# Two transformer blocks with a mixture of experts: the experts' outputs are added in DRAM by the scatter

## The chip, the cores and the metric

The kernel runs on one core of a Trainium2 chip, in fp32. The metric is the device time of one execution in microseconds; the time before is 1733.12 us, the median of three runs (1729.29 to 1733.12).

## The reference

512 tokens of width 1024 go through a first block (a hybrid mixer, then a mixture of experts) and a second block (attention and gating branches). The change lies where the first block ends and the second begins:

```
h = rmsnorm(x, norm2_g)
logits = h @ w_router + b_router                  # 32 experts
top_vals, top_idx = top_k(logits, 4)
top_gates = softmax(top_vals)
for expert e, its tokens xb:
    gate, up = xb @ w_gate[e] + b_gate[e], xb @ w_up[e] + b_up[e]
    y = (glu(gate) * (clip(up) + 1)) @ w_down[e] + b_down[e]
x2 = x + sum over a token's 4 experts of top_gates * y
x  = rmsnorm(x2, normf_g)
h3 = rmsnorm(x, norm_g_2); proj = h3 @ w_in_2     # second block; its v comes first
```

## The kernel before

The kernel is written for the five engines by hand. Each engine's program is in the order of the code, and semaphores tie them together; there is no scheduler. Weights are fp32 and are split in two parts, a high one (ACT, line 1079, into one of five places WH) and a low one (DVE, line 1428), so that three matmuls on line 555 give a product of fp32 accuracy. A weight piece is 1 MB. SP loads it (line 490) into one of ten landing places while the experts run, as soon as PE has finished with the piece that was there.

In the expert stage POOL first writes the lists: for each of 128 slots of an expert, which token stands there. 16 scatters write them to `listd`, one load brings them back (line 2093), and ACT's and PE's work on the first three experts doesn't need them, as DVE works out their rows directly (`dst0`, `tok0`, line 1751). For each expert POOL gathers the rows of its tokens from `h2d` (line 2083). `h2d` is stored by ACT's queue as the norm is ready (line 1201), and ACT and DVE wait for the last of it (`s_h2`). PE turns the rows (line 797), multiplies with gate, up and down (12 pieces of weights), ACT copies the result out of PSUM into `ys` (line 1265), and POOL scatters it (line 2104) to `yd` in DRAM, which has one row for each of the 4 x 512 pairs of token and expert. Slots that hold no token are left out by the scatter. Experts come by size, even places with up to 128 tokens, odd ones with up to 64.

The join is `sync_second`, `tensor_join`, `scalar_join` and `vector_join`, over four groups j of 128 tokens. SP waits for all scatters, for PE's last expert (`s_mm`, `s_tl`), and loads the four rows of each token from `yd` (lines 539 and 541). PE multiplies the down biases by the gates (`tensor_down_bias`) and DVE adds them to X (line 1815). `tensor_combine(j)` multiplies three of the four rows by diagonal matrices of the gates, which POOL makes (line 2144), and sums them in PSUM; DVE adds the fourth by itself (line 1825) and then the sum (line 1828). Then both norms: times the gain (line 1832), squares by ACT (lines 1307, 1312), the last multiplication (line 1840). PE turns the result (line 587), ACT keeps the high part and DVE the low part (line 1446), and the first product of the second block, `tensor_v2`, can run on that group. Code for experts with more tokens than slots (`further_...`) is a branch that is jumped over when there are none.

Of the kernel before, what the change touches and what calls it, by code (L numbers as in the profile page):

```python
# [30 lines left out]
NI = 3  # L31
# [43 lines left out]
def program(nc, x, norm1_g, w_in, ig_b, fg_b, conv_w, head_norm_g, pool_w, pool_scale, w_out, norm2_g,  # L75
# [189 lines left out]
    hot = reg("hot", [128, 4, 128], F16, 63)  # L265
    w1 = reg("w1", [128, 4, D], F32, 0)
# [12 lines left out]
    dg = [reg(f"dg{i}", [128, K, 128], F32, 80 + 2 * i) for i in range(2)]  # L279
# [111 lines left out]
    yk = [[reg(f"yk{i}{k}", [128, 2, D], F32, 32 + 16 * i + 4 * k) for k in (0, 2)] for i in range(2)]  # L391
    yk.append([by_rows(ring[1 + i]) for i in range(2)])
    yk.append(yk[0])

# [19 lines left out]
    s_yk = [sem(f"outputs_{j}_landed") for j in range(4)]  # L414
# [24 lines left out]
    s_dg, s_cb, s_cr, s_gain, s_sq, s_eps = (sem(n) for n in ("weight_diagonals", "combined", "x2_ready", "x2_times_gain", "x2_squared", "epsilon_spread"))  # L439
    s_bm, s_br = sem("down_biases"), sem("down_biases_added")  # L440
# [22 lines left out]
    turn_banks = [(4, 7), (5, 6), (4, 7), (5, 6)]  # L463
    out_banks = [0, 1, 3]
# [31 lines left out]
    def sync_experts():  # L496
        for p in range(8):
            load(n_g[0, p])
        S.wait_ge(s_sig, 1)
# [82 lines left out]
    def turn(j, src, bank_read):  # L582
        for half in range(2):
            b = turn_banks[j][half]
# [353 lines left out]
    def tensor_combine(j):  # L938
        i = j % 2
        if j >= 2:  # L940
            P.wait_ge(s_cr, j - 1)
        else:
            P.wait_ge(s_br, j + 1)
        P.wait_ge(s_dg, j + 1)
        if j:
            P.wait_ge(s_yk[j], 32)
        for k in range(K - 1):
            if j == 0:
                P.wait_ge(s_x[k], 32)
            for hf in range(2):  # L950
                last = mm(PS[:, 2 * i + hf, :], dg[i][:, k], yk[j][k // 2][:, k % 2, 512 * hf:512 * hf + 512], k == 0, k == K - 2)
        last.then_inc(s_cb, 1)

    def tensor_turn3(j):
        P.wait_ge(s_norm, 9 + j)
        if j == 0:
            P.wait_ge(s_br, 4)
        turn(j, HG[j % 2], lambda half: P.wait_ge(s_tall_lo, 8 + 2 * (j - 2) + half + 1) if j >= 2 else None)

    def tensor_v2(c):  # L960
        mul = by_token(h3, l3)
        P.wait_ge(s_tall_lo, 8 + 2 * c + 2)
        P.wait_ge(s_cr, 3 if c < 2 else 4)
# [3 lines left out]
    def tensor_join():  # L967
        for j in range(4):
            tensor_down_bias(j)
        tensor_combine(0)  # L970
        tensor_combine(1)
        tensor_turn3(0)
        tensor_combine(2)
        tensor_turn3(1)
        tensor_combine(3)
        tensor_turn3(2)
        tensor_v2(0)
        tensor_turn3(3)
        for c in range(1, 4):
            tensor_v2(c)  # L980
# [107 lines left out]
    def keep_turned(j, first, o_all):  # L1088

        for half in range(2):  # L1090
            A.wait_ge(s_turn, first + half + 1)
            pv = PS[:, turn_banks[j][half], :].rearrange("p (k t) -> p k t", k=4)
# [1057 lines left out]
    whole = 1  # L2150
# [216 lines left out]
```

## Time and profile before

| What | Value |
|---|---|
| Median of 3 runs | 1733.12 us (1729.29 to 1733.12) |
| Profiled execution | 1728.2 us, span 1726.7 us |
| PE, DVE, ACT, POOL busy | 95%, 78%, 69%, 14% of the span |
| Expert stage, from first to last `ys` | 307.9 to 1286.0 us |
| HBM read and written | 482.20 and 21.41 MB |

The profile is of one execution. Its busy shares are averages over stages: in the expert stage PE, DVE and the transfers are all over nine tenths busy, and in the second block PE alone is. The join, about 1286 to 1336 us, is the one place where PE waits for a chain of small steps.

### The profile page before, as it was taken

Reading aid. Unit: us, or ns where it says so; the run is one execution under the profiler, and the core shown is the slowest. Engines: PE = TensorE matmul, PEld = TensorE weight load, DVE = VectorE, ACT = ScalarE, POOL = GpSimd, SP = SyncE. Lnnn points to the kernel's source line nnn. Section 1 sums busy time; section 2 is a strip of 40 time slices with the busy share of each in tenths; the row PEclk is TensorE's granted clock in tenths of the full one; section 3 lists DMA queues with packets and bytes.
Section 4 is the critical chain, followed back from the end, with each engine's and each line's share of the span. In section 5 each row is a group of like instructions: output and inputs, shape, how many; then the busy total and the mean of one; then the engine's idle time right before and its main releaser. Section 6 shows DMA issues by size and latency. Waiting matters only on the chain.

```text
span 1726.7 us, 19499 instructions
## 1 busy us (share of the span) xinstructions
PE 1635.4 (95%) x7513; PEld 1311.9 (76%) x7513; DVE 1353.2 (78%) x1039; ACT 1192.7 (69%) x931; POOL 243.7 (14%) x173
## 2 busy tenths in 40 slices
PE   6999987999999999999999999999978999999998
PEld 5877866877787787787787787787754877778886
DVE  4576697999999999999999999999958325865343
ACT  4344366888888888888889889889853256664232
POOL 1402037131120110110210211211010000000000
PEclk9999988999999999999999999999989999999999
DMA  8312377999999999999999999999946321213221
GB/s 286 132 49 74 106 262 282 394 420 416 415 414 407 403 417 412 403 417 411 400 414 411 404 414 409 404 407 413 394 170 266 99 72 49 74 56 113 90 78 49
DMA packets 96622, 488.03 MB, mean 283 GB/s; under 512 B 14648, under 2 KB 16368, under 8 KB 46608
## 3 DMA queue, kind: packets, MB, share of 16 engines
q1 hardware_dynamic: 81696, 462.64, 67.5%
q0 software_dynamic: 10624, 18.35, 2.9%
q10 hardware_dynamic: 4208, 5.77, 1.0%
q8 instruction: 61, 1.00, 0.2%
q14 instruction: 33, 0.27, 0.0%
HBM read 482.20 MB, written 21.41 MB: 292 GB/s over the span
## 4 chain that ended last, share of the span: by engine, by line
PE 74%; DVE 14%; ACT 7%; issue 4%; DMA 1%; ACTq 0%; SPq 0%; DVEq 0%
PE PS L555 65%; ACT WH L1079 5%; DVE low L1428 4%; DVE WL L1428 4%; PE PS L797 3%; PE PS L1014 1%; DVE eu L1769 1%; DVE eu L1774 1%; PE PS L1026 1%; PE PS L811 1%; DVE hl L1760 1%; PE PS L667 0%; DMA h2d<-HV 0%; PE PS L1007 0%; DMA ring<-in_w_in_dram 0%
## 5 line engine op out<-in xcount | busy, mean ns | idle before, releaser
L1079 ACT ACTIVATE WH<-land 128x2048 fp32r<-128x2048 f32 x210 | 396.5, 1912 | 141.7 <-PE PS L555 141.1
L1079 ACT ACTIVATE WH<-ring 128x2048 fp32r<-128x2048 f32 x218 | 411.7, 1912 | 90.0 <-PE PS L555 83.7
L1428 DVE TENSOR_TENSOR low<-ring,WH 128x2048 fp32r<-128x2048 f32 x194 | 437.2, 2286 | 22.5 <-ACT WH L1079 21.5
L1428 DVE TENSOR_TENSOR WL<-land,WH 128x2048 fp32r<-128x2048 f32 x190 | 427.7, 2286 | 23.6 <-ACT WH L1079 22.9
L555 PE MATMUL PS<-WH,xh 128*128 128x512 f32 x512 | 161.0, 396 | 3.9 <-DVE low L1428 3.1
L2104 POOL DMA_INDIRECT yd<-ys,lists x29 | 46.8, 1615 | 773.7 <-ACT ys L1265 773.7
L555 PE MATMUL PS<-WH,hh 128*128 128x512 f32 x512 | 149.1, 393 | 1.5 <-DVE hh L1758 1.5
L555 PE MATMUL PS<-WH,xs 128*128 128x512 f32 x512 | 143.9, 404 | 1.7 <-DVE xs L1758 1.7
L555 PE MATMUL PS<-WH,xl 128*128 128x512 f32 x512 | 137.2, 390 | 0.0
L1428 DVE TENSOR_TENSOR WL<-ring,WH 128x2048 fp32r<-128x2048 f32 x24 | 54.8, 2289 | 98.8 <-ACT WH L1079 98.8
L555 PEld LDWEIGHTS PS<-WH,xs 128*128 128x128 f32 x512 | 98.0, 194 | 21.9 <-issue 2.1
L555 PEld LDWEIGHTS PS<-WH,hh 128*128 128x128 f32 x512 | 96.7, 189 | 22.1 <-ACT hh L1221 1.9
L555 PE MATMUL PS<-h,WH 128*128 128x512 f32 x288 | 113.4, 394 | 0.0
L555 PE MATMUL PS<-l,WH 128*128 128x512 f32 x288 | 112.2, 389 | 0.0
L555 PEld LDWEIGHTS PS<-WH,xl 128*128 128x128 f32 x512 | 96.0, 188 | 20.7 <-DVE xl L1760 0.2
L555 PEld LDWEIGHTS PS<-WH,xh 128*128 128x128 f32 x512 | 93.8, 189 | 22.4 <-DVE low L1428 3.9
L2083 POOL DMA_INDIRECT xg<-h2d,lists x29 | 84.8, 2926 | 13.2 <-issue 8.5
L1428 DVE TENSOR_TENSOR low<-land,WH 128x2048 fp32r<-128x2048 f32 x20 | 45.7, 2288 | 49.3 <-ACT WH L1079 49.3
L555 PE MATMUL PS<-low,hh 128*128 128x512 f32 x284 | 83.3, 397 | 0.0
L555 PE MATMUL PS<-WL,xh 128*128 128x512 f32 x264 | 81.7, 391 | 0.0
L555 PE MATMUL PS<-WH,hl 128*128 128x512 f32 x256 | 69.7, 394 | 9.3 <-DVE hl L1760 9.3
L555 PE MATMUL PS<-low,xh 128*128 128x512 f32 x248 | 76.8, 391 | 0.0
(430 smaller groups left out, 2989.6 us busy)
## 6 DMA issues: line engine op xcount, KB each, us to landing
land<-in_w_up_dram SPq DMA_DIRECT2D x71, 1024.0 KB, 8.1
ring<-in_w_down_dram SPq DMA_DIRECT2D x71, 1024.0 KB, 8.7
ring<-in_w_gate_dram SPq DMA_DIRECT2D x66, 1024.0 KB, 8.4
land<-in_w_gate_dram SPq DMA_DIRECT2D x62, 1024.0 KB, 8.5
ring<-in_w_up_dram SPq DMA_DIRECT2D x57, 1024.0 KB, 8.0
land<-in_w_down_dram SPq DMA_DIRECT2D x57, 1024.0 KB, 8.3
ring<-in_w_in_dram SPq DMA_DIRECT2D x19, 1024.0 KB, 11.4
land<-in_w_in_dram SPq DMA_DIRECT2D x13, 1024.0 KB, 5.2
```

The lines of the kernel that those rows point to most:

```text
L555: return P.matmul(ps, a, b, start=start, stop=stop)
L797: last = P.transpose(PS[:, 6 + k // 4, 128 * (k % 4):128 * (k % 4) + 128], pairs_[:, k // 2, k % 2], ident)
L811: last = P.matmul(PS[:, b0 + hf, :], foldw, lows[:, hf], start=False, stop=True, skip_group_check=True)
L1014: last = P.matmul(flat[:, OFF[i] + 128 * (i2 - i):OFF[i] + 512 - 128 * i], tri[:, 0 if i2 == i else 1], part[:, OFF[i2]:OFF[i2] + 512 - 12 ...
L1026: last = P.matmul(flat[:, OFF[i]:OFF[i] + 512 - 128 * i], kT[r0:r0 + 64, ch, 128 * i:128 * i + 128], nq[r0:r0 + 64, ch, 128 * i:512], star ...
L1079: A.activation(WH[buf[n]], lands[spot[n]], ACT.Copy).then_inc(s_hi, 1)
L1428: V.tensor_tensor(WLn[n], lands[spot[n]], WH[buf[n]].bitcast(F32), SUB).then_inc(s_lo, 1)
L1760: V.tensor_tensor(lo, PS[:, 6:8, :].rearrange("p h (k t) -> p (h k) t", k=4), hi.bitcast(F32), SUB).then_inc(s_tl, 1)
L1769: V.tensor_scalar(eu, PS[:, 2:4, :], 7.0, -7.0, MIN, MAX).then_inc(s_eu, 1)
L1774: V.scalar_tensor_tensor(eu, eu, 1.0, eg, ADD, MUL).then_inc(s_eh, 1)
L2083: G.indirect_dma_start(xg[i], None, h2d, bass.IndirectOffsetOnAxis(rows, 0), bounds_check=T - 1, oob_is_err=False).then_inc(s_xg[i], 16)
L2104: G.indirect_dma_start(yd, bass.IndirectOffsetOnAxis(dst0[:, e:e + 1] if e < NI else lists[:, e, 0:1], 0), ys[e % 2].rearrange("p h f -> p ...
```

## The change

`yd` goes. In its place stands `accd`, one row of 1024 for each of 512 tokens. SP stores x into it at the start of the expert stage. The lists carry a token's number and its gate, so ACT multiplies the expert's output by the gate as it copies it out of PSUM, and the scatter adds (`compute_op=ADD`) to the token's row. Each scatter waits for the one before, since two of them can hold the same token. ACT waits for the lists at the first expert. The join loads four tiles of sums, 0.5 MB each, adds the biases, and works in a new order: two groups are normed before the first is turned, and each group has PSUM banks of its own. POOL has no work in the join.

```diff
     def sync_experts():
         for p in range(8):
             load(n_g[0, p])
+        for j in range(4):
+            S.wait_ge(s_x1, 2 * j + 2)
+            S.dma_start(accv[j], X[:, j]).then_inc(s_acc, 16)
         S.wait_ge(s_sig, 1)
...
     def sync_second():
         S.wait_ge(s_y[0], 8 * E)
         S.wait_ge(s_y[1], 8 * E)
-        S.wait_ge(s_mm, done[second])
-        S.wait_ge(s_tl, 2 * E)
         for j in range(4):
-            if j == 2:
-                S.wait_ge(s_hi, second)
-                S.wait_ge(s_lo, second)
-            if j == 3:
-                S.wait_ge(s_cr, 1)
-            for k in range(K if j == 0 else 0):
-                S.dma_start(yk[0][k // 2][:, k % 2], yv[0][:, k]).then_inc(s_x[k], 16)
-            for k in (0, 1) if j else ():
-                S.dma_start(yk[j][k], yv[j][:, 2 * k:2 * k + 2]).then_inc(s_yk[j], 16)
-        S.wait_ge(s_cr, 3)
+            S.dma_start(X[:, j], accv[j]).then_inc(s_sum_in[j], 16)
         for n in range(second + NS, NP):
             load(n)
...
-    def tensor_combine(j):
...
     def tensor_join():
         for j in range(4):
             tensor_down_bias(j)
-        tensor_combine(0)
-        tensor_combine(1)
         tensor_turn3(0)
-        tensor_combine(2)
         tensor_turn3(1)
-        tensor_combine(3)
+        tensor_v2(0)
         tensor_turn3(2)
-        tensor_v2(0)
+        tensor_v2(1)
         tensor_turn3(3)
-        for c in range(1, 4):
-            tensor_v2(c)
+        tensor_v2(2)
+        tensor_v2(3)
...
-        A.activation(ys[e % 2], PS[:, 4:6, :], ACT.Copy).then_inc(s_ys, 1)
+        if e == 0:
+            A.wait_ge(s_small, 416)
+        A.activation(ys[e % 2], PS[:, 4:6, :], ACT.Copy, scale=lists[:, e, 1:2].bitcast(F32)).then_inc(s_ys, 1)
...
-        for j in range(4):
-            squares(j)
+        squares(0)
+        squares(1)
+        keep_turned(0, 16, h3, join_banks)
+        keep_turned(1, 18, h3, join_banks)
+        squares(2)
+        keep_turned(2, 20, h3, join_banks)
+        squares(3)
...
     def vector_slots():
         step = lambda o: o.then_inc(dv.sem, dv.one())
         step(V.tensor_scalar(ri, P1, -1.0, None, ADD))
+        V.wait_ge(s_ek, 1)
+        step(V.reciprocal(sm, sm))
...
+        V.tensor_tensor(GK, GK, sm.unsqueeze(2).broadcast_to([128, 4, 4]), MUL).then_inc(s_gk, 1)
...
-        step(V.tensor_scalar(chosen[:, :, :, 1], chosen[:, :, :, 0], 2, None, ALU.arith_shift_right))
+        step(V.tensor_scalar(chosen[:, :, :, 0], chosen[:, :, :, 0], 2, None, ALU.arith_shift_right))
+        V.wait_ge(s_gk, 1)
+        step(V.tensor_copy(chosen[:, :, :, 1].bitcast(F32), GK))
...
-        for j in range(4):
-            V.wait_ge(s_bm, j + 1)
-            V.tensor_tensor(X[:, j], PS[:, 2 * j:2 * j + 2, :].rearrange("p b f -> p (b f)"), X[:, j], ADD).then_inc(s_br, 1)
         V.wait_ge(s_gf, 32)
 
         def combined(j):
             i = j % 2
-            if j:
-                V.wait_ge(s_yk[j], 32)
-            else:
-                V.wait_ge(s_x[K - 1], 32)
-            V.wait_ge(s_br, j + 1)
-            V.scalar_tensor_tensor(X[:, j], yk[j][1][:, 1], GK[:, j, K - 1:K], X[:, j], MUL, ADD).then_inc(dv.sem, dv.one())
-            V.wait_ge(dv.sem, dv.n)
-            V.wait_ge(s_cb, j + 1)
-            V.tensor_tensor(X[:, j], PS[:, 2 * i:2 * i + 2, :].rearrange("p b f -> p (b f)"), X[:, j], ADD).then_inc(s_cr, 1)
+            V.wait_ge(s_bm, j + 1)
+            V.wait_ge(s_sum_in[j], 16)
+            V.tensor_tensor(X[:, j], PS[:, 2 * j:2 * j + 2, :].rearrange("p b f -> p (b f)"), X[:, j], ADD).then_inc(s_cr, 1)
...
         combined(0)
+        combined(1)
         twice_normed(0)
-        combined(1)
-        low_turned(0, 16, h3, l3)
         twice_normed(1)
+        low_turned(0, 16, h3, l3, join_banks)
         combined(2)
...
     def gpsimd_scatter(e):
         G.wait_ge(s_ys, e + 1)
-        G.indirect_dma_start(yd, bass.IndirectOffsetOnAxis(dst0[:, e:e + 1] if e < NI else lists[:, e, 0:1], 0), ys[e % 2].rearrange("p h f -> p (h f)"), None,
-                             bounds_check=T * K - 1, oob_is_err=False).then_inc(s_y[e % 2], 16)
+        if e:
+            G.wait_ge(s_y[(e - 1) % 2], 16 * ((e - 1) // 2 + 1))
+        else:
+            G.wait_ge(s_acc, 64)
+        G.indirect_dma_start(accd, bass.IndirectOffsetOnAxis(tok0[:, e:e + 1] if e < NI else lists[:, e, 0:1], 0), ys[e % 2].rearrange("p h f -> p (h f)"),
+                             None, bounds_check=T - 1, oob_is_err=False, compute_op=ADD).then_inc(s_y[e % 2], 16)
```

On PE, the join before reads as follows, after the biases and up to the first matmul of v2. `yk` and `ring` hold rows of `yd`, `dg` the diagonals, `HG` the normed group that is turned:

```order
L555 MATMUL PS<-bd,GtT 128x512 x8
L555 MATMUL PS<-yk_268,dg_222 128x512 x4
L555 MATMUL PS<-yk_269,dg_222 128x512 x2
L555 MATMUL PS<-yk_270,dg_223 128x512 x4
L555 MATMUL PS<-yk_271,dg_223 128x512 x2
L587 MATMUL PS<-C,HG_220 128x128 x8
L555 MATMUL PS<-ring_52,dg_222 128x512 x4
L555 MATMUL PS<-ring_53,dg_222 128x512 x2
L587 MATMUL PS<-C,HG_221 128x128 x8
L555 MATMUL PS<-yk_268,dg_223 128x512 x4
L555 MATMUL PS<-yk_269,dg_223 128x512 x2
L587 MATMUL PS<-C,HG_220 128x128 x8
```

The same place after the change, from the biases to the start of v2 0:

```order
L546 MATMUL PS<-bd,GtT 128x512 x8
L578 MATMUL PS<-C,HG_223 128x128 x8
L578 MATMUL PS<-C,HG_224 128x128 x8
L546 MATMUL PS<-WH_56,h_226 128x512
L546 MATMUL PS<-WL_61,h_226 128x512
L546 MATMUL PS<-WH_56,l_227 128x512
L546 MATMUL PS<-WH_56,h_226 128x512
```

Four blocks of six matmuls are gone, and v2 follows the turn of the second group where it followed that of the third.

On DVE, the join before, from the four adds of the biases on (`l` is the low half of a turned group):

```order
L1815 TENSOR_TENSOR X<-PS,X 128x1024 x4
L1825 SCALAR_TENSOR_TENSOR X<-yk_269,GK,X 128x1024
L1828 TENSOR_TENSOR X<-PS,X 128x1024
L1832 TENSOR_TENSOR HG_220<-X,GF 128x1024
L1834 TENSOR_SCALAR st<-st 128x1
L1434 RECIPROCAL st<-st 128x1
L1840 SCALAR_TENSOR_TENSOR HG_220<-HG_220,st,G_219 128x1024
L1825 SCALAR_TENSOR_TENSOR X<-yk_271,GK,X 128x1024
L1828 TENSOR_TENSOR X<-PS,X 128x1024
L1832 TENSOR_TENSOR HG_221<-X,GF 128x1024
L1834 TENSOR_SCALAR st<-st 128x1
L1446 TENSOR_TENSOR l_226<-PS,h_225 128x4x128 x2
```

And after the change, from the first add on:

```order
L1792 TENSOR_TENSOR X<-PS,X 128x1024
L1796 TENSOR_TENSOR HG_223<-X,GF 128x1024
L1798 TENSOR_SCALAR st<-st 128x1
L1792 TENSOR_TENSOR X<-PS,X 128x1024
L1796 TENSOR_TENSOR HG_224<-X,GF 128x1024
L1798 TENSOR_SCALAR st<-st 128x1
L1407 RECIPROCAL st<-st 128x1
L1804 SCALAR_TENSOR_TENSOR HG_223<-HG_223,st,G_222 128x1024
L1407 RECIPROCAL st<-st 128x1
L1804 SCALAR_TENSOR_TENSOR HG_224<-HG_224,st,G_222 128x1024
L1419 TENSOR_TENSOR l_227<-PS,h_226 128x4x128 x2
L1792 TENSOR_TENSOR X<-PS,X 128x1024
```

The adds of the biases and the fourth rows are gone, and both gains stand ahead of the first norm, the low half of group 0 behind the second.

## Rows read from the trace of the kernel before

**Rows 1.** The page's part 4: shares of the chain by line
```profile
PE PS L555 65%; ACT WH L1079 5%; DVE low L1428 4%; DVE WL L1428 4%; PE PS L797 3%; PE PS L1014 1%; DVE eu L1769 1%; DVE eu L1774 1%; PE PS L1026 1%; PE PS L811 1%; DVE hl L1760 1%; PE PS L667 0%; DMA h2d<-HV 0%; PE PS L1007 0%; DMA ring<-in_w_in_dram 0%
```

**Rows 2.** Waits, 400 to 1200 us: who for whom, total, times, longest
```profile
ACT WH L1079 <- PE PS L555: 87.7, 105, 1.6
```

**Rows 3.** One line each: count, ns min/median/max, first and last start
```profile
L1265 ACT ACTIVATE ys<-PS x32: 1005/1010/1024, 307.9 to 1286.0; 128x1024 f32<-128x1024 f32 x32
...
L1254 ACT ACTIVATE eg<-PS,C x32: 1095/1104/1118, 250.0 to 1255.7; 128x1024 f32<-128x1024 f32 x32
```

**Rows 4.** Windows: length; PE, PEld, DVE, ACT, POOL; clock, DMA, GB/s
```profile
400.00:1180.00 780.00, 752.07 (x3479) 615.35 (x3477) 748.18 (x391) 685.69 (x452) 114.98 (x50) 0.99 1.01 410
724.00:764.00 40.00, 38.26 (x172) 31.47 (x171) 39.31 (x22) 35.60 (x24) 9.37 (x4) 0.96 1.01 422
```

**Rows 5.** Transfers: share of POOL's queue, then issues, KB, us to landing
```profile
q0 software_dynamic: 10624, 18.35, 2.9%
...
land<-in_w_in_dram SPq DMA_DIRECT2D x13, 1024.0 KB, 5.2
...
yk<-yd SPq DMA_DIRECT2D x4, 512.0 KB, 5.4
...
yd<-ys,lists POOLq DMA_INDIRECT x29, 8.5
```

**Rows 6.** Transfers into ring, 400 to 1200 us
```profile
DMA to landing us min/median/max: 5.6/8.4/12.9
```

**Rows 7.** Timeline, join: start, us, engine, line, operation, [idle before]
```profile
1286.28 11.51 PE L555 MATMUL PS<-bd,GtT 32*128 32x512 f32 x16 [0.42 <-issue]
...
1287.75 0.97 POOL L2104 DMA_INDIRECT yd<-ys,lists  x1 [18.05 <-ACT ys L1265]
...
1293.60 1.77 SPq L539 DMA_DIRECT2D yk<-yd  x4
...
1298.28 4.61 DVE L1815 TENSOR_TENSOR X<-PS,X 128x1024 f32<-128x1024 f32 x4
...
1299.55 6.84 PE L555 MATMUL PS<-yk,dg 128*128 128x512 f32 x12 [1.76 <-DVE X L1815]
...
1306.50 1.22 DVE L1828 TENSOR_TENSOR X<-PS,X 128x1024 f32<-128x1024 f32 x1 [2.42 <-PE PS L555]
...
1307.75 1.06 ACT L1307 ACTIVATE JK<-X 128x1024 f32<-128x1024 f32 x1 [12.52 <-DVE X L1828]
...
1307.75 1.23 DVE L1832 TENSOR_TENSOR HG<-X,GF 128x1024 f32<-128x1024 f32 x1
...
1310.72 1.28 DVE L1840 SCALAR_TENSOR_TENSOR HG<-HG,st,G 128x1024 f32<-128x1024 f32 x1
...
1312.06 1.09 PE L587 MATMUL PS<-C,HG 128*128 128x128 f32 x8
...
1316.16 1.29 DVE L1446 TENSOR_TENSOR l<-PS,h 128x512 fp32r<-128x512 f32 x2 [0.33 <-ACT h L1093]
```

**Rows 8.** Chain behind the join: start us, us, what
```profile
1335.62 38.12 PE PS L555 x168
```

**Rows 9.** Windows about the first combining matmul, columns as above
```profile
1296.00:1300.00 4.00, 2.24 (x4) 0.67 (x3) 4.00 (x4) 0.00 (x0) 0.00 (x0) 0.50 0.98 380
1304.00:1308.00 4.00, 3.59 (x9) 1.44 (x8) 1.55 (x3) 0.25 (x1) 1.04 (x1) 1.00 1.00 422
```

**Rows 10.** Timeline: a small DVE operation, POOL's gather behind the lists
```profile
245.60 0.17 DVE L1787 RECIPROCAL sm<-sm 128x4 f32<-128x4 f32 x1
...
301.86 2.18 POOL L2083 DMA_INDIRECT xg<-h2d,lists  x1 [4.62 <-DMA lists<-listd]
```

**Rows 11.** Timeline: SP's loads, the last store of h2d, ACT's wait
```profile
207.15 6.32 SPq L490 DMA_DIRECT2D land<-in_w_up_dram  x3
...
217.48 0.33 ACTq L1201 DMA_DIRECT2D h2d<-HV  x1
...
225.12 3.71 ACT L1079 ACTIVATE WH<-ring 128x2048 fp32r<-128x2048 f32 x2 [1.95 <-DMA h2d<-HV]
```

More of the change, by code:

```diff
@@ L278, in program @@
     HG = [reg(f"HG{i}", [128, D], F32, 72 + 4 * i) for i in range(2)]
-    dg = [reg(f"dg{i}", [128, K, 128], F32, 80 + 2 * i) for i in range(2)]
     JK3 = place("JK3", [128, D], F32, B3)
@@ L463, in program @@
     turn_banks = [(4, 7), (5, 6), (4, 7), (5, 6)]
+    join_banks = [(2 * j, 2 * j + 1) for j in range(4)]
     out_banks = [0, 1, 3]
@@ L580, in project, with turn @@
                 unit(n0 + kh, kh, c, npc, mul)
-    def turn(j, src, bank_read):
+    def turn(j, src, bank_read, banks=turn_banks):
         for half in range(2):
-            b = turn_banks[j][half]
+            b = banks[j][half]
             bank_read(half)
@@ L936, in tensor_down_bias @@
         last.then_inc(s_bm, 1)
-    def tensor_combine(j):
-        i = j % 2
-        if j >= 2:
-            P.wait_ge(s_cr, j - 1)
-        else:
-            P.wait_ge(s_br, j + 1)
-        P.wait_ge(s_dg, j + 1)
-        if j:
[L946 to L952, printed above, removed]
     def tensor_turn3(j):
         P.wait_ge(s_norm, 9 + j)
-        if j == 0:
-            P.wait_ge(s_br, 4)
-        turn(j, HG[j % 2], lambda half: P.wait_ge(s_tall_lo, 8 + 2 * (j - 2) + half + 1) if j >= 2 else None)
+        turn(j, HG[j % 2], lambda half: None, join_banks)
     def tensor_v2(c):
@@ L1439, in normed, with low_turned @@
         return V.scalar_tensor_tensor(o, X[:, j], st[:, col:col + 1], g, MUL, MUL)
-    def low_turned(j, first, hi, lo):
+    def low_turned(j, first, hi, lo, banks=turn_banks):
         for half in range(2):
             V.wait_ge(s_tall, first + half + 1)
-            pv = PS[:, turn_banks[j][half], :].rearrange("p (k t) -> p k t", k=4)
+            pv = PS[:, banks[j][half], :].rearrange("p (k t) -> p k t", k=4)
             o = (slice(None), slice(4 * half, 4 * half + 4), slice(128 * j, 128 * j + 128))
@@ L1785, in vector_experts @@
         vector_further_count()
-        V.wait_ge(s_ek, 1)
-        V.reciprocal(sm, sm).then_inc(dv.sem, dv.one())
-        V.wait_ge(dv.sem, dv.n)
-        V.tensor_tensor(GK, GK, sm.unsqueeze(2).broadcast_to([128, 4, 4]), MUL).then_inc(s_gk, 1)
-        V.wait_ge(s_gk, 1)
         spread_out(Gt, GK).then_inc(s_sp, 1)
@@ L2079, in gpsimd_gather @@
         G.wait_ge(s_ix, min(e + 1, NI))
-        rows = tok0[:, e:e + 1] if e < NI else lists[:, e, 1:2]
+        rows = tok0[:, e:e + 1] if e < NI else lists[:, e, 0:1]
         if e >= 2:
@@ L2150, in program @@
     whole = 1
-    for name, count in (("pick", 9), ("index", 1), ("slots", 4), ("ask", 1), ("turn", 1), ("turned", 1), ("bias", 1), ("load0", 32),
+    for name, count in (("pick", 14), ("index", 1), ("slots", 5), ("ask", 1), ("turn", 1), ("turned", 1), ("bias", 1), ("load0", 32),
                         ("mul0", 1), ("load1", 32), ("mul1", 1), ("gate", 1), ("sigmoid", 1), ("glu", 3), ("turn_mid", 1),
@@ L2205, in further_vector @@
         V.scalar_tensor_tensor(di, PS[:, 4, 0:1], -1.0, vi, ADD, ADD).then_inc(s_step, 1)
-        V.wait_ge(s_step, it * whole + (order["slots"] + 2))
+        V.tensor_copy(gs, PS[:, 5, 0:1]).then_inc(s_step, 1)
+        V.wait_ge(s_step, it * whole + (order["slots"] + 3))
         V.tensor_scalar(ti, di, 2, None, ALU.arith_shift_right).then_inc(s_step, 1)
```

60 lines of the change are left out of this document (24 added, 36 removed).

## Prediction

> **What bounds the kernel now.** I read the page's chain first [rows 1]: two thirds of the span is PE's matmuls on line 555, the rest mostly the conversions of weights by ACT and DVE. Then the waits of the expert stage, 400 to 1200 us [rows 2]: the longest by far beside POOL's idle ones is ACT's 87.7 us for PE, and no engine waits for a load of weights. So the 32 experts (ys is written 32 times, 307.9 to 1286.0 us, 31.6 us apart [rows 3]) run at PE's pace. But the windows [rows 4] show the transfers close behind: 410 GB/s over 400 to 1180 us, 422 over the 40 us from 724, where the queue never runs dry, with dips elsewhere, where SP has no free place to load into. I take 422 as what the 16 engines can move here, so 2.8% of the stage, 27.5 us of 978, is spare. Loads land in 8.4 us at the median and 12.9 at worst [rows 6]; a quiet one takes 5.2 [rows 5]. A load is issued when PE frees one of ten places and is read when PE is five pieces further; 12 pieces in 31.6 us make that 13.2 us (estimate). The margin is 4.8 us at the median and nearly nothing for the worst.
>
> The second limit is the join [rows 7]. PE's 24 combining matmuls come in four groups (the first, 6.84 us, is shown), between which DVE and ACT norm one group of tokens after the other. From 1335.62 us on PE runs 168 matmuls without a gap, 38.12 us, 0.227 each [rows 8]; three quarters of v2 (72 matmuls, 16.3 us) are still in it, so v2 ends at 1352.0. What follows hangs on PE, so a gain there is carried to the end.
>
> **The change, part by part, in the join.** Removed: 8 MB of loads of yd, the 24 matmuls, POOL's four diagonals, DVE's four adds of the fourth row of each token; the four adds of the biases merge with the adds of the sums. SP no longer waits for PE and waits for the scatters alone.
>
> New course, worked from [rows 7]. The last scatter is issued at 1287.75; before, SP was let go at 1293.60, 5.8 us later. The add must also fetch the old row; no row shows that. From below it is free, from above it doubles the landing (+5.8). I take +1.5, since the engines are idle and each has some four rows: 1295.1. Four loads of 512 KB follow; such loads of yk took 5.4 us at the median [rows 5], and I take 4.8 for the first: X of group 0 is there at 1300. DVE is free at 1298.3, when the old adds began. Add 1.22 and gain 1.23 for group 0, the same for group 1: 1304.9. ACT squares each group twice (1.06 and some 0.2 to read the sum out): 1301.2 to 1304.0 with the root of group 0, first square of group 1 at 1305.3, on which DVE's epsilon waits, its root at 1306.8. So DVE's last multiplication (1.28 behind a small reciprocal) ends at 1306.9 for group 0 and at 1308.4 for group 1. PE turns group 0 (1.09), DVE keeps its low half (1.29): v2's first quarter could start at 1309.8. From there PE has 4 x 24 matmuls at 0.227 (5.45 each) and two turns of 1.09 between them; groups 2 and 3 are normed beside v2 0 and v2 1. The end is 1309.8 + 21.8 + 2.2 + 0.1 = 1333.9.
>
> The clock takes some back. In 1296 to 1300 PE had a granted clock of 0.50 after a gap, with 1.00 back in 1304 to 1308, some 4 us after the combining matmuls began [rows 9]. In the new order PE idles from 1297.8 to 1306.9, and then has only turns. The turns at 0.5 cost 2.2 us each, so v2 0 starts at 1311.3; 4 us of it at half clock cost 2 us more. The end is then 1337.4, and the join gains 1352.0 - 1337.4 = 14.6 us. Bounds: no loss of clock and an immediate add give 19.6; a doubled landing (4.3 us more than I take) and 8 us at half clock (about 2 us more) give 8.
>
> **In the expert stage.** The scatters now read as well: 512 tokens x 4 rows of 4 KB, 8.4 MB more. POOL's queue moved 18.35 MB, gathers and scatters almost all, in 2.9% of the engines' span [rows 5], 50.1 us: 2.73 us per MB. One more row-time per added row is 22.9 us of all engines. From below the add costs nothing; one extra row-time fits into the 27.5 us spare; two are 45.8, 18 beyond it; if an engine stood still for each row as long as the last scatter took to land (5.8 us [rows 7]), 128 rows per engine would be 742 us. I take one row-time, by the nearest row, POOL's queue. It fits on the average and not quite everywhere: per pair of experts it is 1.4 us, and the worst load had no margin, so between 0 and 16 x 1.4 = 23 us can show. I take 4 us, since the median load has 4.8 to give and the queue empties once in each pair.
>
> The Trainium skill, "Collectives: The Full Stack", section on the bandwidth ceiling, says that an adding transfer is slower because it needs two source reads on one ring, and halves the rate, not because of the addition. No row here shows it; by itself it gives the same one row-time, 22.9 us, and says nothing on reads of HBM that come back late.
>
> POOL now waits for the scatter before; it was issued some 31 us earlier and lands in 8.5 [rows 5], so nothing waits. Behind it in POOL's queue stands the next gather, which is issued ahead of need. ys is reused two experts later, over 60 us on. ACT's ys with a scale from memory: the like form, eg with a bias from memory, takes 1104 ns against 1010 [rows 3]; 32 x 0.094 = 3.0 us on an engine busy 88% of the stage, on the chain about a tenth of the time: 0.3. From below it is nothing.
>
> **At the start of the stage.** DVE gets a copy of 16 elements and has a reciprocal and a product ahead of the slots instead of behind them: three times 0.17 [rows 10], 0.5 us before POOL can write the lists. The new wait of ACT is covered: the lists are there at 301.86 [rows 10], ys 0 is written at 307.9 [rows 3]; behind ACT's ys stand the conversions of weights, so a slip of over 6 us would stop PE too.
>
> SP now stores x, 2 MB, after its loads for expert 0. It is idle then: the third load is issued by 213.5, and SP goes on to wait for the order of the experts. But ACT waits until 225.12 for h2d, whose last part was issued at 217.48 [rows 11], and the first gather hangs on it. 2 MB more at 422 GB/s are 5.0 us of the engines. If the two queues share evenly, h2d is hardly later, as a load of 1 MB stood beside it before too. Bounds 0 and 5.0; I take 1.5.
>
> The Trainium skill, "DMA: Bandwidth & Descriptors", "Queues, rings and completion order", says that an engine goes round between its queues packet by packet. By that rule h2d gets every other turn whatever stands in SP's queue, and the term would be near 0; strictly in order of issue it would be 5.
>
> **Sum.** -14.6 + 4.0 + 0.3 + 0.5 + 1.5 = -8.3 us. The span 1726.7 becomes 1718.4; the profiled execution took 1728.2, 1.5 more than its span, so 1719.9. The median of the runs is 1733.12, 4.9 above that; with the same distance the new median is 1724.8, say 1725.
>
> **Rivals.**
> 1. The transfers become the bound of the expert stage (slower). The place is the 16 engines between 310 and 1286 us. For it: 422 of 422 GB/s most of the time, and the worst load without margin. Against it: no wait for a load in 800 us, and a spare 2.8%. It decides from the point at which an added row costs more than 1.2 row-times above the plain one (27.5 / 22.9), and eats the whole rest of the gain (12.3 us) from 1.7. At 3 extra row-times: 68.7 - 27.5 = 41 us, 37 more than I count, 1762.
> 2. The gain of the join is mostly spent (no change). The last scatter lands in twice the time and the clock stays low for 8 us: the gain is 8 instead of 14.6, and 1731.4 follows; with the h2d term at 5.0 too it is 1735. For it: the clock of 0.50 lasted from before 1296 past 1300. Against: the engines are idle at 1288.
> 3. The add is free in the shadow of the weights and the clock comes back at once: -19.6 + 0.5 + 0.3, 1714. For it: the median margin of 4.8 us.
>
> **How the numbers follow.** The forecast (1718 to 1731) has 0.45, rival 1 0.25, rival 2 0.15, rival 3 0.15. A measurement tells 0.3%, 5.2 us, from no change: faster is below 1727.9, slower above 1738.3. Faster: rival 3 and four fifths of the forecast, 0.51. Slower: rival 1 and a little of rival 2, 0.29. Same: 0.20. Eight in ten lie between 1712 and 1752, which takes in two extra row-times (1739) and leaves out the far end of rival 1.
>
> **What would show it.** In the profile after: PE's first v2 matmul near 1311 minus what the stage shifts, and v2's end 14 to 15 us earlier against the last ys. ACT's waits in 400 to 1200 us must still name PE; if they name loads of ring or land, and PE's idle time grows, rival 1 is right. The distance of ys 0 and ys 31 (978.1 us before) gives the stage's price; the landing of the scatters beside 8.5 and of the last beside 5.8 gives the add's. The wait for h2d shows the term at the start. The forecast is wrong if the 978.1 grows by more than 12 us, or if the first sum lands later than 15 us after the last ys.

## The result, and the profile after

| | before | changed | |
|---|---|---|---|
| median of 4 runs each, us | 1731.50 (1729.29 to 1733.12) | 1710.26 (1709.16 to 1713.16) | ratio 0.9882, 95% interval 0.9870 to 0.9895 |
| profiled execution, us | 1728.20 | 1710.51 | |
| its span, us | 1726.7 | 1709.2 | -17.5 |

The change makes the kernel 21 us faster, 1.2%. The forecast was 1725 with a range of 1712 to 1752: the sign was right, the time lies below the range. The nearest of my four cases was rival 3, 1714.

I split both spans at marks that both traces have: the first and the last copy of ys, the first addition of sums to X in the join ("X0"), the first and the 96th product of v2. The before and after columns are differences of starts read from the timelines; the last column is worked from the forecast's own steps.

| us | before | after | forecast |
|---|---|---|---|
| start of the span to ys 0 | 307.95 | 309.94 (+2.0) | +2.0 |
| ys 0 to ys 31 | 978.00 | 978.21 (+0.2) | +4.3 |
| ys 31 to the 96th product of v2 | 65.63 | 46.03 (-19.6) | -14.6 |
| from there to the end | 375.10 | 375.01 (-0.1) | 0 |
| sum | | -17.5 | -8.3 |

**The expert stage.** Four views of the changed kernel, 400 to 1200 us: the window, ACT's waits, the copies of ys, and how long a load into ring takes to land (the last line of that answer).

```profile
400.00:1180.00 780.00, 752.66 (x3481) 616.46 (x3480) 748.02 (x391) 687.02 (x451) 112.65 (x49) 0.99 1.01 410
```

```profile
ACT WH L1048 <- PE PS L546: 87.1, 107, 1.7
```

```profile
L1236 ACT ACTIVATE ys<-PS,lists x32: 1091/1102/1113, 309.9 to 1288.1; 128x1024 f32<-128x1024 f32 x32
...
DMA to landing us min/median/max: 5.5/9.9/11.9
```

```profile
DMA to landing us min/median/max: 6.8/9.7/13.7
```

The window is that of before within a tenth of a percent [rows 4], and ACT still waits for PE alone, 87.1 us against 87.7 [rows 2]. What changed is beneath: loads take 9.7 us at the median instead of 8.4 and 13.7 at worst instead of 12.9 [rows 6], scatters 9.9 instead of 8.5 [rows 5], and POOL's queue holds the engines for a larger share, with the same packets and bytes:

```profile
q0 software_dynamic: 10624, 18.35, 4.2%
```

4.2% of 1709.2 us less 2.9% of 1726.7 is 22 us, where the forecast had 22.9. So the price of the adding was sized right in the engines' time; no time of the kernel was paid for it. The share is the time that packets took. It is no measure of idle time that was filled: over 400 to 1180 us the DMA share reads 1.01 before [rows 4] and after.

**The join.** The timeline of the changed kernel, rows in the columns of [rows 7].

```profile
1288.15 1.11 ACT L1236 ACTIVATE ys<-PS,lists 128x1024 f32<-128x1024 f32 x1 [0.89 <-PE PS L802]
...
1288.49 12.11 PE L546 MATMUL PS<-bd,GtT 32*128 32x512 f32 x16 [0.44 <-issue]
...
1290.02 1.55 POOL L2072 DMA_INDIRECT accd<-ys,lists  x1 [17.30 <-ACT ys L1236]
...
1293.92 2.29 DVE L1401 TENSOR_TENSOR WL<-ring,WH 128x2048 fp32r<-128x2048 f32 x1 [16.84 <-ACT WH L1048]
...
1296.13 4.49 DVE L1401 TENSOR_TENSOR low<-land,WH 128x2048 fp32r<-128x2048 f32 x2
...
1296.58 1.84 SPq L533 DMA_DIRECT2D X<-accd  x4
...
1300.53 1.22 DVE L1792 TENSOR_TENSOR X<-PS,X 128x1024 f32<-128x1024 f32 x1
...
1307.19 3.67 PE L578 MATMUL PS<-C,HG 128*128 128x128 f32 x16 [6.59 <-DVE HG L1804]
...
1310.57 0.63 PE L546 MATMUL PS<-WH,h 128*128 128x512 f32 x1
...
1311.04 0.40 PE L546 MATMUL PS<-WL,h 128*128 128x512 f32 x1
```

SP is let go 6.6 us after the last scatter was issued (5.8 before). The first sum is issued for at 1296.58 and its X0 stands at 1300.53, 3.95 later. DVE's three conversions of weights end at 1296.13 + 4.49 = 1300.62 (neighbouring rows overlap by a tenth), so the sums and DVE become ready at the same moment. X0 shows no wait at all: such a row names neither of them. From 1307.19 two turns run at half clock, 1.84 us each in this row, and v2 starts at 1310.57. The chain ends the join without a gap, in turns of v2's quarters and turns of blocks:

```profile
1310.87 5.56 PE PS L546 x24
1316.42 0.87 PE PS L578 x8
1317.30 5.49 PE PS L546 x24
1322.79 0.87 PE PS L578 x8
1323.66 21.56 PE PS L546 x95
```

Granted clock, 1292 to 1296 us and then 1300 to 1312, where PE does next to nothing until 1307:

```profile
1292.00:1296.00 4.00, 4.00 (x6) 1.53 (x5) 2.08 (x1) 4.00 (x4) 0.00 (x0) 0.50 0.66 145
...
1300.00:1304.00 4.00, 0.60 (x1) 0.00 (x0) 3.97 (x5) 2.10 (x3) 0.00 (x0) 0.50 1.02 413
1304.00:1308.00 4.00, 0.81 (x4) 0.81 (x5) 3.81 (x7) 2.97 (x8) 0.00 (x0) 0.50 1.05 394
1308.00:1312.00 4.00, 4.00 (x20) 3.68 (x19) 3.48 (x5) 2.71 (x5) 0.00 (x0) 0.64 0.87 323
```

The first of these rows shows PE busy throughout, with the bias rows, and yet at 0.50. The low clock doesn't begin in the gap: it begins at 1290.4, 1.9 us after the bias rows do, and those 12 us of products on 32 partitions don't end it.

**The start.** SP's stores of x and what ACT waits for, in the columns of [rows 11]:

```profile
214.28 3.02 SPq L500 DMA_DIRECT2D accd<-X  x4
...
218.26 0.33 ACTq L1170 DMA_DIRECT2D h2d<-HV  x1
...
227.90 3.71 ACT L1048 ACTIVATE WH<-ring 128x2048 fp32r<-128x2048 f32 x2 [3.99 <-DMA h2d<-HV]
...
230.66 1.09 POOL L2047 DMA_INDIRECT xg<-h2d,tok  x1 [7.04 <-DVE tok L1731]
```

From the issue of h2d to the end of the wait it is 9.6 us instead of 7.6 [rows 11].

### The profile page after: what moved, and what is told of

It is laid out like the page before. It is cut to its first block, busy times and chain, and to the rows that moved or that the text cites. A ratio compares the mean times of both kernels' runs of the same rounds, so it can differ in the third digit from the quotient of the medians.

```text
span 1709.2 us, 19409 instructions
## 1 busy us (share of the span) xinstructions
PE 1615.4 (95%) x7465; PEld 1304.9 (76%) x7465; DVE 1343.9 (79%) x1032; ACT 1196.1 (70%) x931; POOL 238.7 (14%) x169
## 3 DMA queue, kind: packets, MB, share of 16 engines
q1 hardware_dynamic: 81408, 458.45, 67.0%
## 4 chain that ended last, share of the span: by engine, by line
PE 75%; DVE 13%; ACT 7%; issue 4%; DMA 1%; ACTq 0%; SPq 0%; DVEq 0%
PE PS L546 66%; ACT WH L1048 5%; DVE low L1401 4%; DVE WL L1401 4%; PE PS L788 3%; PE PS L983 1%; DVE eu L1747 1%; DVE eu L1752 1%; PE PS L995 1%; PE PS L802 1%; PE PS L578 1%; DVE hl L1738 1%; DMA h2d<-HV 1%; PE PS L658 0%; PE PS L976 0%
## 5 line engine op out<-in xcount | busy, mean ns | idle before, releaser
L1401 DVE TENSOR_TENSOR WL<-land,WH 128x2048 fp32r<-128x2048 f32 x190 | 427.7, 2286 | 23.5 <-ACT WH L1048 22.9
L2072 POOL DMA_INDIRECT accd<-ys,lists x29 | 61.2, 2109 | 774.3 <-ACT ys L1236 774.3
L546 PE MATMUL PS<-WL,xs 128*128 128x512 f32 x268 | 74.6, 410 | 0.0
```

The source lines that it names most:

```text
L546: return P.matmul(ps, a, b, start=start, stop=stop)
L1401: V.tensor_tensor(WLn[n], lands[spot[n]], WH[buf[n]].bitcast(F32), SUB).then_inc(s_lo, 1)
L2072: G.indirect_dma_start(accd, bass.IndirectOffsetOnAxis(tok0[:, e:e + 1] if e < NI else lists[:, e, 0:1], 0), ys[e % 2].rearrange("p h f -> ...
```

## Experiments

All start from the changed kernel, with one thing rewritten in a branch that these inputs never enter. Besides the median of each I give its marks, counted from the last copy of ys as above.

**The control.**

> The changed kernel itself, as the control for the runs beside it (it only reads the count again inside a branch that isn't taken). Expected 1710 to 1713 us, some 20 below the kernel before; from the last ys to the end of v2 46.4 us, from ys 0 to ys 31 978 us. If the gain of 20 were an accident of the first runs, it would lie near 1718 instead.

Measured: 1710.63 us (1709.69 to 1714.97), ratio to before 0.9876 (0.9860 to 0.9893), before's median in the same comparison 1731.74. Its profiled execution was its slowest: ys stage 979.8 instead of 978.2, 96th product at 46.73, the rest 376.6. So one execution's marks are good to about 1.5 us in the stage and in the rest, and to 0.7 in the join; finer differences below are read from single rows only. The traces show PE's clock behind all three. It stood at 0.50 for 37.5 us of the control's stage and for 30.7 in the trace of the change (27.3 in before's); behind the join the control has one more such stretch, at 1397 us. In the join it came back 24.4 us after the last copy of ys instead of 22.7, and the control's v2, which begins at 1312.62, starts at half clock:

```profile
1312.00:1316.00 4.00, 4.00 (x16) 3.27 (x15) 3.97 (x6) 3.35 (x6) 0.00 (x0) 0.65 0.33 123
```

**The old order, with the sums.** Sums as in the change, but the join in the order of before: one block normed, turned and kept after the other, v2 behind the third turn.

```
-  tensor_turn3(0); tensor_turn3(1); tensor_v2(0); tensor_turn3(2); tensor_v2(1); ...
+  tensor_turn3(0); tensor_turn3(1); tensor_turn3(2); tensor_v2(0); tensor_turn3(3); ...
   (ACT and DVE: squares, combined and twice_normed one block at a time again)
```

> The sums stay in DRAM, but the join goes back to the order of before: each group is normed to its end before the next begins, v2 follows the turn of the third group. Theory 1, that data path and order share the gain of 19.6 us in the join: DVE and ACT hand each group back and forth in some 6.5 us, the last turn ends near 55.4 - 16.4 = 39 us behind the last ys and v2 at 55.4 instead of 46.4, so 9 us slower than the control. Rival, that the 24 removed matmuls (22.9 us of PE) were the whole bound: same as the control within 2 us.

Measured: 1720.48 us (1720.37 to 1720.88), ratio 0.9935 (0.9919 to 0.9952). The 96th product stands at 55.09. PE's part of its timeline:

```profile
1306.98 1.97 PE L578 MATMUL PS<-C,HG 128*128 128x128 f32 x8 [5.74 <-DVE HG L1800]
1313.15 1.97 PE L578 MATMUL PS<-C,HG 128*128 128x128 f32 x8 [4.20 <-DVE HG L1800]
1319.32 1.97 PE L578 MATMUL PS<-C,HG 128*128 128x128 f32 x8 [4.20 <-DVE HG L1800]
1320.94 0.78 PE L546 MATMUL PS<-WH,h 128*128 128x512 f32 x1
```

PE idles 4.20 us per block, for DVE, with all turns at half clock. So of the join's 19.6 us the sums in place of the four rows give 65.63 - 55.09 = 10.5, and the order, with v2's quarters laid into the norms, 55.09 - 46.03 = 9.1. In the medians it is 11.3 and 9.9.

**The addition in the scatter.** The same transfers and waits, the row in memory overwritten and not added to (the sums then hold the last expert's output alone).

```
-  bounds_check=T - 1, oob_is_err=False, compute_op=ADD)
+  bounds_check=T - 1, oob_is_err=False)
```

> The scatters write and don't add (the sum over a token's experts and x is left out). Theory 1, that the one extra read per row lies in spare transfer time: ys 0 to ys 31 stays at 978 us, POOL's queue falls from 4.2% back to 2.9%, the last scatter lands 0.7 us sooner, total within 1.5 us of the control. Rival, that the add costs the stage something which another part gives back: 3 to 5 us faster than the control.

Measured: 1710.61 us (1708.95 to 1715.18), ratio 0.9875; the control had 1710.63. Stage 979.86 against 979.84. The queue and the landing of loads into ring:

```profile
q0 software_dynamic: 10624, 18.35, 2.9%
```

```profile
DMA to landing us min/median/max: 5.9/8.4/12.3
```

Both are back where they were before the change, and the time isn't moved: the addition's 22 us of packet time cost the kernel nothing. Nor were they all added to the total. SP's queue, with the same 458.45 MB, has 67.4% of the span here and 66.8% in the control, 10 us less, so the two queues together took only 12 us more with the addition. The last scatter landed in 5.5 us instead of the control's 6.2.

**Every output added twice.** A second adding scatter of the same rows behind each one, 8.4 MB more through POOL's queue (the sums come out too large).

```
+  G.indirect_dma_start(accd, ..., compute_op=ADD).then_inc(s_tw, 16)
+  G.wait_ge(s_tw, 16 * e + 16)
   G.indirect_dma_start(accd, ..., compute_op=ADD).then_inc(s_y[e % 2], 16)
```

> Each expert's output is added twice (the second addition waits for the first; the sums are x plus twice the experts). It doubles the cost in transfers: 2048 more rows of two row-times, 45 us of all 16 engines. Theory 1, that 27.5 us of the stage's transfer time are spare and 22.2 are used up: the loads fall behind and ys 0 to ys 31 grows by about 40 us, with ACT waiting for loads. Rival, that the loads' margin of some 13 us per piece hides far more than the mean rate tells: the stage stays at 978 us. Both: 6.5 us more at the join, since the last addition comes after the last but one has landed.

Measured: 1751.01 us (1749.54 to 1752.71), ratio 1.0121 (1.0104 to 1.0138). The stage grows to 1011.5, by 32 to 33 us, where I expected 40, and X0 comes 3.5 us later, where I expected 6.5. POOL's queue, the landing of loads into ring and three of the waits, 400 to 1200 us:

```profile
q0 software_dynamic: 15232, 26.76, 6.7%
```

```profile
DMA to landing us min/median/max: 11.3/14.4/18.4
```

```profile
ACT WH L1049 <- PE PS L547: 32.5, 44, 1.3
...
ACT WH L1049 <- DMA land<-in_w_gate_dram: 21.2, 28, 1.5
ACT WH L1049 <- DMA ring<-in_w_gate_dram: 18.9, 23, 1.9
```

Here rival 1 is real: ACT's wait for PE shrinks to 32.5 us and loads take its place. The queue's share is 6.7% of 1748.2 us, 67 us above before's 50; 33 of them show, 34 don't. That a price of 22 shows as nothing and one of 67 as 33 is what a spare near my 27.5 us, used before anything is paid, would give; two points don't prove it. PE's granted clock over 400 to 1180 us is also lower here, 0.96 against 0.98 in the control and 0.99 in the change, so a part of the 33 us may be PE's work at half clock and not transfer time.

**ACT's scale.** Outputs copied without their weight.

```
-  A.activation(ys[e % 2], PS[:, 4:6, :], ACT.Copy, scale=lists[:, e, 1:2].bitcast(F32))
+  A.activation(ys[e % 2], PS[:, 4:6, :], ACT.Copy)
```

> ACT copies ys without the gates (the weights of the experts are left out). ys takes 1.01 instead of 1.10 us. Theory: the 0.09 us x 32 = 2.9 us are beside PE's work, except for the last one, so within 0.5 us of the control. Rival: ACT's 1.10 us stand before the next conversion of weights on the path, 2 to 3 us faster.

Measured: 1711.39 us (1709.59 to 1714.68), ratio 0.9885: the control's time. The copy takes 1009 ns at the median instead of 1102, so 32 x 0.09 us vanish without trace.

**x stored later.** SP stores x only when h2d has landed.

```
+  S.wait_ge(s_h2, 64)
   for j in range(4):
       S.dma_start(accv[j], X[:, j]).then_inc(s_acc, 16)
```

> SP waits for h2d to have landed before it stores x. Theory 1, that the stores of x beside h2d cost the 2.0 us by which ACT's wait for h2d grew: 2.0 us faster than the control, ACT's wait back from 4.0 to 2.0 us. Rival, that the 2.0 us are drift between executions: same as the control.

Measured: 1712.82 us (1712.52 to 1713.68), ratio 0.9892: no gain, the expectation failed. h2d did land early, 7.4 us after its last issue (7.6 before the change, and 9.1 to 10.1 in the eleven kernels that store x beside it), and ACT's wait for it is gone; another is in its place. ACT's waits 214 to 232 us, the control first:

```profile
ACT WH L1048 <- DMA h2d<-HV: 4.4, 1, 4.4
```

```profile
ACT GK L1185 <- DVE nm L1613: 3.6, 1, 3.6
```

The cause stands in the windows of 216 to 224 us, again the control first:

```profile
216.00:220.00 4.00, 3.53 (x32) 3.29 (x32) 3.49 (x2) 3.02 (x5) 0.00 (x0) 1.00 0.98 317
220.00:224.00 4.00, 1.96 (x18) 1.84 (x17) 3.52 (x20) 3.30 (x10) 1.84 (x2) 0.81 0.94 340
```

```profile
216.00:220.00 4.00, 4.00 (x21) 4.00 (x20) 2.01 (x1) 2.98 (x4) 0.00 (x0) 0.51 0.94 288
220.00:224.00 4.00, 4.00 (x21) 4.00 (x20) 2.03 (x13) 1.37 (x2) 0.00 (x0) 0.50 0.81 325
```

In this execution PE ran the router's last 32 products at half clock, 6.88 us instead of 3.66, and ACT could begin the gates (GK) at 225.00 instead of 222.93. In its trace the clock fell at 216.1 us, in the control's at 222.5. The same half clock stands there in the traces of the old order and of the doubled addition, where x is stored as in the change, so the edit is not its cause. Which executions get it, and whether the late store would gain 2 us in one that doesn't, is open: only one execution of this kernel was profiled, and its four timed runs show no gain.

**Idle products in PE's gap.** If the low clock cost more than the two turns, work in the gap ahead of them should win time. 14 products that nothing reads, between the third and fourth block's bias rows, then five in place of 14.

```
-  for j in range(4):
+  for j in range(3):
       tensor_down_bias(j)
+  for _ in range(14):                      # 5 in the second kernel
+      mm(PS[:, 7, :], ident, C[:, 0:512], True, True)
   tensor_turn3(0)                          # first kernel: the fourth bias behind both turns,
+  tensor_down_bias(3)                      # second: ahead of them
```

> 14 idle matmuls of 128 by 512 fill PE's gap ahead of the first turn, the biases of group 3 move behind the second turn. Theory 1, that the clock cost only 1.5 us in the changed kernel, in the two turns: they fall from 3.7 to about 2.2 us in sum, v2 begins 0.7 us sooner less the 1.7 us of biases before it, so the same or up to 1 us slower. Rival, that the clock still cost the 3.5 us that I had forecast: 2 us faster.

Measured, one run: 1717.52 us. The clock was up (1.00 from 1304 us on), the turns 0.88 us apart, but 14 products last until 1313.95, so the first turn came at +24.5 and the 96th product at 51.73. Too many; all that this run tells is that v2 was no shorter than in the trace of the change, 23.5 us from its first to its 96th product against 23.6. It was 1 us shorter than the control's 24.5, where the clock was low for v2's first 2.1 us.

> Five idle products between the third and the fourth block's bias rows keep TensorE busy to about +19, until the first turn. Theory 1: the turns then take 0.88 us instead of 1.76 each; since VectorE is busy with the second block's gain meanwhile, v2's first product starts 0.2 to 0.9 us earlier than at +22.4, v2 itself is as long (23.5 us from its first to its 96th), the time is the same within 0.3%. So the clock costs the changed kernel under 1 us here. Theory 2: the low clock costs v2 too, the 96th comes 2 us or more earlier.

Measured: 1711.55 us (1710.96 to 1713.38), ratio 0.9888. PE's timeline:

```profile
1295.81 6.55 PE L546 MATMUL PS<-C 128*128 128x512 f32 x10
1302.29 1.98 PE L546 MATMUL PS<-bd,GtT 32*128 32x512 f32 x4
1306.17 3.48 PE L578 MATMUL PS<-C,HG 128*128 128x128 f32 x16 [1.91 <-DVE HG L1807]
1309.30 0.78 PE L546 MATMUL PS<-WH,h 128*128 128x512 f32 x1
```

The windows behind the idle products, two us each:

```profile
1304.00:1306.00 2.00, 0.27 (x1) 0.00 (x0) 1.90 (x4) 1.88 (x5) 0.00 (x0) 1.00 1.04 390
1306.00:1308.00 2.00, 1.83 (x10) 1.46 (x11) 1.94 (x4) 0.96 (x3) 0.00 (x0) 0.67 1.06 391
1308.00:1310.00 2.00, 2.00 (x10) 1.90 (x9) 1.85 (x3) 1.25 (x3) 0.00 (x0) 0.50 0.95 349
```

The clock was up when the idle work ended and still up at the turns' start, 1.9 us later, but fell within the first turn. So the turns took 3.5 us for both and not the 1.8 that I expected, and v2 began at half clock. Its first product stands at +22.18 instead of +22.43, its 96th at 46.02 instead of 46.03: no gain, as theory 1 has it for the time, though by a clock that was only half held. In the first of these two kernels the clock didn't fall again behind the idle products, so its v2 of 23.5 us is the length at full clock. The low clock then costs the change the two turns' 1.8 us (3.67 against 1.91 us for both) and 0.1 us of v2, and in the control's execution 1 us of v2.

**Who holds X0.** Two edits, apart and together: the last expert's addition left out, and the third conversion of weights (for the product behind v2) moved on DVE behind the first block's low halves.

```
   def gpsimd_scatter(e):
       G.wait_ge(s_ys, e + 1)
+      if e == E - 1:
+          return
...                                        # and SP waits for the 31st addition alone
-      S.wait_ge(s_y[1], 8 * E)
+      S.wait_ge(s_y[1], 8 * E - 16)
```

```
-  low(second + NS - 1)
+  low(second + NS - 2)
   ...
   low_turned(0, 16, h3, l3, join_banks)
+  low(second + NS - 1)
   combined(2)
```

> Leaves out the last expert's addition into the sums; SyncE then waits for the 31st alone. From here X0 is the first addition of sums and bias rows in the join (1300.53 us in the trace after), counted from the last ys copy, where it stands at +12.4. Theory 1: two things are ready at +12.1 and +12.5 at once, the first sum's load and VectorE's three conversions of weights ahead of it, so taking 6.5 us of landing away leaves X0 at +12.3 to +12.6 and the time the same as the control, within 0.3%. Theory 2: the sums alone hold the join; X0 then comes at +6 to +7 and the time falls by 5 to 6 us, to about 1705.

> All that the changed kernel does, but the third conversion of weights, which serves a product behind v2, comes on VectorE behind the first block's low halves. VectorE is then free at +10.3. Theory 1: X0 moves only to the landing of the first sum, from +12.4 to about +12.2, and the time is the same. Theory 2: VectorE was what held X0; it comes at +10.4, the time falls by 2 us.

> Both edits: the last addition left out, the third conversion moved. Theory 1 (two holders, ready together): only now X0 moves, to VectorE's +10.3 or +10.4; the 96th matmul of v2 starts about 2 us earlier than in the control (+44 instead of +46), the time falls by about 2 us (0.1%). If the time or X0 doesn't move, a third holder is there: the last bias rows or ScalarE.

| us from the last copy of ys | changed | last addition out | conversion moved | both |
|---|---|---|---|---|
| first sum landed | 12.1 | before ys 31 | 11.7 | before ys 31 |
| X0 | 12.39 | 12.50 | 11.86 | 10.23 |
| v2's first product | 22.43 | 22.53 | 21.90 | 20.27 |
| third turn | 28.12 | 28.36 | 29.52 | 27.89 |
| v2's 96th product | 46.03 | 46.28 | 47.50 | 45.87 |
| median of 4, us | 1710.26 | 1712.58 | 1713.14 | 1711.51 |

With the first sum landed 8.7 us before the last copy of ys, 21 us before X0, X0 doesn't move; with DVE free early it moves by half a microsecond, and now waits for the sums, as the first row shows; only both together bring it to DVE's second conversion, the second row:

```profile
1297.93 1.23 DVE L1792 TENSOR_TENSOR X<-PS,X 128x1024 f32<-128x1024 f32 x1 [1.75 <-DMA X<-accd]
```

```profile
1297.77 2.28 DVE L1401 TENSOR_TENSOR low<-land,WH 128x2048 fp32r<-128x2048 f32 x1
1299.97 1.22 DVE L1792 TENSOR_TENSOR X<-PS,X 128x1024 f32<-128x1024 f32 x1
```

Theory 1 holds for X0 in all three. It fails for the end: I expected +44 with both, and v2's 96th product stands at 45.87. The moved conversion delays the third block on DVE, in this row of the kernel with the conversion moved:

```profile
1307.83 2.28 DVE L1401 TENSOR_TENSOR low<-land,WH 128x2048 fp32r<-128x2048 f32 x1
1310.03 1.22 DVE L1792 TENSOR_TENSOR X<-PS,X 128x1024 f32<-128x1024 f32 x1
```

The third turn then comes 7.6 us after v2's first product instead of 5.7, and PE waits. Two microseconds taken out of the first place where DVE held the join came back in a later one. None of these kernels reached v2's 96th product more than 0.2 us before the changed kernel.

## Why the prediction was wrong

**The expert stage: +4.0 forecast, +0.2 measured.** This is the step that failed in kind. One row-time per added row was right (22.9 forecast, 22 measured). The doubled addition bears it out: the second adding scatter of all rows took 45 us of POOL's queue, 22 for the addition, which leaves 23 for a plain one (estimate). The Trainium skill, "Collectives: The Full Stack", section on the bandwidth ceiling, has a reduce-scatter at half the rate of an all-gather because its add needs two source reads; the two prices here, 45 and 23, agree. The 27.5 us spare are not refuted (34 by the doubled addition, with the doubt named there).

What was wrong is the step from "it fits on the average" to "the worst load had no margin". I had set the slowest landing, 12.9 us, against an estimated mean need of 13.2 us. The traces have both for each load: the n-th issue of a load of weights (428 in each trace) belongs to ACT's n-th conversion. For the loads issued between 400 and 1180 us:

| us | before | changed | control | plain scatter | added twice |
|---|---|---|---|---|---|
| issue to ACT's reading, least / median / most | 10.9 / 13.9 / 17.9 | 10.9 / 13.9 / 18.2 | 10.9 / 13.9 / 18.1 | 10.9 / 13.9 / 18.2 | 12.5 / 14.6 / 21.2 |
| landing to reading, least | 2.08 | 1.94 | 1.21 | 2.58 | 0.02 |
| landing to reading, median | 5.33 | 3.95 | 3.48 | 5.24 | 0.25 |

(In the trace of before the landing is known for 206 of the 294 loads.) The mean need was nearly right, but the slowest load of before, 12.9 us, was read 17.3 us after its issue and had 4.4 us in hand; the tightest of those known had 2.1. The addition took 1 to 2 us of this at the median, and no wait for a load came of it. With the addition doubled half of the loads had 0.25 us or less left, and there ACT waited. So the term is nothing and not 4.0. The allowance was in the trace of before; I had listed "no wait for a load in 800 us" as evidence against rival 1 and charged 4 us regardless.

**The join: -14.6 forecast, -19.6 measured.** Right mechanism, each of three terms too dear:

| us | forecast | measured |
|---|---|---|
| ys 31 to X0 | 14.05 | 12.39 |
| X0 to v2's first product | 11.3 | 10.04 |
| v2's first to its 96th | 25.9 | 23.60 |

The first: the landing of the scatter I took as 7.3 us, it was 6.6; for the first sum 4.8, it was 3.95. The median of such loads was taken from four that compete; the first of four landed in 3.65, the last in 6.1. The second: the norms took what I had added up (first turn 6.7 us after X0, forecast 6.9), and the turns at half clock 1.84 us instead of 2.2, since I took the 1.09 of [rows 7], the length of a whole turn, where the next work starts 0.87 us after a turn's start (the chain's rows above; twice that at half clock). The third is the largest part and a plain mistake: I let v2 run at half clock for 4 us, by [rows 9], where the clock came back some 4 us after the combining matmuls began. But PE begins again with the turns at 1307.19, 3.4 us before v2; v2's first product lasts 0.63 us, the next 0.40, the length at full clock. The cost was counted once in the turns and a second time in v2. That so little of the low clock was left for v2 is in part luck of this execution: in the control the clock came back 5.5 us after the first turn began instead of 3.7, and v2 took 24.5 us, still 1.4 less than forecast. The other 0.4 us are the two turns at 0.87. My reading of [rows 9] was also wrong on how the low clock came: not after a gap, but while PE ran the bias rows (they begin at 1286.28 [rows 7], and the clock is at 0.50 from 1288.8 on).

That the first half of v2 would run beside the norms of groups 2 and 3 without a gap was right, and so was the split that I hadn't made: half of the gain is the data path, half the order.

**The start: +2.0 forecast, +2.0 measured,** though in single executions. ys 0 stood at 307.9 to 310.9 us in the eleven kernels that store x as the change does, and at 307.95 in the one trace of before. For h2d +2.0 was measured of 1.5 forecast, between 0 by packet-wise turns (the Trainium skill, "DMA: Bandwidth & Descriptors", "Queues, rings and completion order") and 5.0 in order of issue; in all eleven it was 1.5 to 2.5. How it carries to ys 0 is not shown: with the conversion moved ACT waited for h2d until 227.26, 2.1 us later than before the change, and ys 0 stood at 307.85. The late store took this wait away without a gain.

**ACT's scale: +0.3 forecast, nothing measured;** below what can be told.

**From the profiled execution to the median.** The forecast was 1719.9 us for a profiled execution, and 4.9 more for the median. 1710.5 was measured, and 1710.3 as the median. Of the 15 us by which the forecast missed, 5.2 are this distance, 1.6 of them because before's own median came out at 1731.50 and not at the 1733.12 that I started from. The profiled execution of before was faster than all its timed runs, with a mean granted clock of 0.982; the runs of before in the control's comparison had 0.977 to 0.980, those of the changed kernel 0.976 to 0.980. The difference of the medians, 21.2 us, holds 3.5 that the two traces don't show, and 0.002 of the clock over a span that PE bounds is 3.4 us (an estimate; the clock as the cause of this distance is not shown).

**Rivals.** Rival 3 had most of the mechanism (addition free, clock soon back), and its 1714 was 4 us off, nearly all of it the distance to the median. That its 19.6 us for the join are the measured figure to a tenth is luck: it had the two turns at full clock, which they weren't, and the 1.09 and the 4.8 us that were too dear. Rival 1 exists, somewhere between one extra row-time, which cost nothing, and the three of the doubled addition, for which it had 41 us in the stage and 33 were measured. Rival 2 did not happen. The chance given to rival 3 was too small: the rows that I had quoted, no wait for a load and a clock back some 4 us after PE's first work, spoke for both of its halves.

## What to carry to other kernels

A stage that shows no wait for a load can have room for more transfer time: here 22 us cost nothing, and 67 cost 33. Don't charge a fraction for the "worst" load by setting the slowest landing against a mean need: pair each load with its use, and read from the trace what it had in hand. Count the clock's return once, from where the traces show it to begin (here the turns, and not the bias rows ahead of them), and expect it to differ between executions. And before moving work away from a wait, list all that becomes ready in the same microsecond, and follow what is moved to its new place: two holders had to go together here, and the time came back two blocks later.

## What the runs showed of the hardware

- An indirect scatter of 4 KB rows that adds to memory took the engines about twice the time of a plain one (POOL's queue from 2.9 to 4.2% of the span for 2048 rows, 22 us of 16 engines), but its last one landed only 0.6 to 0.7 us later (5.5 to 6.2, 5.8 to 6.5). The "twice" is by the doubled addition: 45 us for 2048 more adding rows, 22 of them the addition's.
- With 410 GB/s moving, median landings of loads went from 8.4 to 9.7 us for 22 us more of engine time, and to 14.4 us for 67, with the bytes of the loads unchanged.
- PE's clock fell to 0.50 1.9 us after the bias rows began (products on 32 partitions) and stayed there for their other 10 us, with PE busy, and in the gap behind them. Idle products on 128 partitions in the place of the last bias rows brought it back to 1.00 after 4 us (from 1295.81 to 1299.9). Without them it was 1.00 again 3.7 us after the turns began in the trace of the change and 5.5 in the control's, with the same program. With 8.5 us of idle products and bias rows ahead and 1.9 us of idleness it was 1.00 at the first turn and 0.50 before that turn's end.
- The same block of 32 small products took 3.66 us at the least and 6.88 at the most, at a clock of 1.00 and 0.51: the clock fell at 216 to 217 us in three traces and at 220 to 223 us in the ten others. Two of the three, the old order and the doubled addition, do the same as the control up to there.
